# A hybrid decoder layer on eight cores: a new order of the steps, prefix values from weight slab 6 on, end groups of 256 columns, halved first slabs

## What was changed

- The order of slabs and steps is new: `hi` is slabs 6 and 7 (11 and 12 before) and its prefix products are spread over the slabs up to 14; `hf` is slabs 17 and 18 (13 and 14), with its prefix heads spread over the gate slabs up to 24; all the memory attention's steps come later; the `up` slabs follow the gate slabs of their branch group instead of alternating with them.
- A slab's `w_hi` buffer is given to the next slab in the order in which buffers are released, so a held slab doesn't hold up the ring. Extra raw buffers open from slabs 12, 20, 20 and 34 on (17, 17, 20 and 20 before). Some steps stand at other places on ScalarE and VectorE than on TensorE (`MOVED`).
- The prefix keys are transposed and reduced head by head (4 separate state banks), not tile by tile. The level of equal positions reads the gates directly, and the other levels of the recurrence's pairs compute only the halves they use.
- `o` and `out` run as three column groups (512, 256, 256), one after another over all k, each with its own sum and statistics; the first layer norm's rows are normalised and turned in four parts of 256 columns.
- Slabs 0 to 3 are loaded, split and multiplied in halves, and the memory's rows come in four parts from the same queue. Square roots' tables are asked for early by a one-column instruction (`root`).

```diff
 
-    chunks = [("memK", 2), ("memV", 2), ("sq", 2), ("hq", 2), ("kv", 1), ("mq", 2), ("hi", 2), ("hf", 2), ("hg", 2)]
-    chunks += [(n, 1 + (n[0] == "g")) for n in (
-        "gate_sw0", "up_sw0", "gate_sw1", "up_sw1", "gate_mx0", "up_mx0", "gate_hg0", "gate_mx1", "up_mx1", "up_hg0",
-        "gate_hg1", "up_hg1")]
-    chunks += [("o", KT // 2)] + [(f"ff{i}", 2) for i in range(NCH_FF)] + [("out", FT // 2)]
-    return chunks
+    chunks = [("memK", 2), ("memV", 2), ("sq", 2), ("hi", 2), ("kv", 1), ("hq", 2), ("mq", 2), ("hg", 2),
+              ("gate_sw0", 2), ("hf", 2), ("gate_sw1", 2), ("gate_mx0", 2), ("gate_mx1", 2), ("up_sw0", 1),
+              ("up_sw1", 1), ("up_mx0", 1), ("up_mx1", 1), ("gate_hg0", 2), ("gate_hg1", 2), ("up_hg0", 1),
+              ("up_hg1", 1)]
+    return chunks + [("o", KT // 2)] + [(f"ff{i}", 2) for i in range(NCH_FF)] + [("out", FT // 2)]
 
 
 CHUNKS = chunk_list()
@@ -65,61 +64,143 @@
 
...
+MORE_FROM = [12, 20, 20, 34]
+WARM_UP = 9
+PREV_AFTER = {1: [0], 2: [1], 4: [2, 3]}
+LATE_AT = [7, 9, 11, 12]
+OWN_AFTER = 2
...
-    "memK": [[("stats", "own"), ("inv", 4), ("norm", "own")], [("ev", "memK")]],
-    "memV": [[("xT", "own"), ("stats", 0), ("inv", 0)], [("norm", 0), ("ev", "memV")]],
-    "sq": [[], [("ev", "sq")]],
-    "hq": [[("xT", 0)], [("stats", 1), ("inv", 1), ("ev", "hq")]],
-    "kv": [[("kv_prev",), ("norm", 1), ("turn", "hq"), ("turn", "sq"), ("ev", "kv")]],
-    "mq": [[("turn", "kv"), ("stats", 2)], [("xT", 1), ("inv", 2), ("norm", 2), ("ev", "mq")]],
-    "hi": [[], [("pre_v", 0), ("ev", "hi"), ("xT", 2), ("stats", 3), ("inv", 3), ("norm", 3), ("pre_v", 1), ("turn", "mq"),
-           ("pre_v", 2), ("xT", 3), ("sw_scores",), ("pre_v", 3), ("sw_norm",), ("mx_scores",)]],
-    "hf": [[("mx_norm",)], [("sw_probs",), ("pre_f", 0), ("ev", "hf"), ("sw_values",), ("pre_f", 1), ("mx_probs",),
-           ("pre_g", 0), ("turn", "hf"), ("pre_g", 1), ("level", 0), ("level", 1), ("pre_f", 2), ("mx_values",),
-           ("pre_g", 2), ("pre_f", 3), ("pre_g", 3), ("pairs", 0)]],
-    "hg": [[("pre_k", 0), ("pre_k", 1), ("level", 2)], [("pre_state", 0), ("pre_k", 2), ("pairs", 1), ("level", 3),
-           ("pre_state", 1), ("pre_k", 3), ("ev", "hg")]],
-    "gate_sw0": [[("pre_state", 2), ("pre_state", 3), ("pairs", 2), ("level", 4)], [("pairs", 3), ("level", 5)]],
-    "up_sw0": [[("ev", "gate_sw0"), ("ev", "up_sw0"), ("pairs", 4), ("level", 6)]],
-    "gate_sw1": [[("pairs", 5)], [("ev", "gate_sw1")]],
-    "up_sw1": [[("pairs", 6), ("ev", "up_sw1")]],
-    "gate_mx0": [[], [("hg_out",), ("ev", "gate_mx0"), ("hg_norm",)]],
-    "up_mx0": [[("ev", "up_mx0")]],
-    "gate_hg0": [[], [("ev", "gate_hg0")]],
-    "gate_mx1": [[], [("turn_hg",)]],
-    "up_mx1": [[("ev", "gate_mx1"), ("ev", "up_mx1")]],
+    "memK": [[("std", 4, 5), ("ev", "memK"), ("stats", "own"), ("stats", 0)], [("inv", 4, 5), ("norm", "own"),
+              ("stats", 1)]],
+    "memV": [[("xT", "own"), ("std", 0, 2), ("inv", 0, 2), ("norm", 0)], [("ev", "memV")]],
+    "sq": [[], [("stats", 2), ("xT", 0)]],
+    "hi": [[("norm", 1), ("ev", "sq")], [("stats", 3), ("ev", "hi"), ("inv", 2, 4), ("turn", "sq")]],
+    "kv": [[("kv_prev",), ("ev", "kv"), ("std", 2, 4), ("pre_v", 0), ("norm", 2), ("turn", "kv")]],
+    "hq": [[("xT", 1), ("ev", "hq"), ("sw_scores",)], [("xT", 2), ("pre_v", 1), ("norm", 3)]],
+    "mq": [[("turn", "hq"), ("sw_norm",)], [("ev", "mq"), ("pre_v", 2), ("turn", "mq"), ("xT", 3)]],
+    "hg": [[("sw_probs",), ("mx_scores",)], [("pre_v", 3), ("mx_norm",), ("ev", "hg")]],
+    "gate_sw0": [[("sw_values",), ("mx_probs",)], [("ev", "gate_sw0")]],
+    "hf": [[("mx_values",), ("ev", "hf")], [("pre_f", 0), ("level", 0), ("turn", "hf")]],
+    "gate_sw1": [[("pre_g", 0), ("ev", "gate_sw1"), ("pairs", 0)], [("pre_f", 1), ("pre_g", 1), ("pre_k", 0),
+                  ("level", 1)]],
+    "gate_mx0": [[("pairs", 1)], [("pre_state", 0), ("pre_k", 1), ("pre_f", 2), ("pre_g", 2)]],
+    "gate_mx1": [[], [("pre_f", 3), ("level", 2), ("ev", "gate_mx0"), ("level", 3), ("ev", "gate_mx1")]],
+    "up_sw0": [[("pre_g", 3), ("pre_state", 1), ("pairs", 2), ("pairs", 3), ("root", 0), ("pre_k", 2),
+                ("pre_k", 3), ("pairs", 4)]],
+    "up_sw1": [[("pre_state", 2), ("ev", "up_sw0"), ("level", 4), ("pairs", 5), ("level", 5)]],
+    "up_mx0": [[("ev", "up_sw1"), ("level", 6), ("ev", "up_mx0"), ("pre_state", 3)]],
+    "up_mx1": [[]],
+    "gate_hg0": [[("pairs", 6), ("ev", "up_mx1"), ("hg_out",), ("hg_norm",), ("turn_keys",)], []],
+    "gate_hg1": [[("ev", "gate_hg0"), ("turn_hg",)], []],
     "up_hg0": [[("ev", "up_hg0")]],
-    "gate_hg1": [[], [("mix", 0)]],
-    "up_hg1": [[("ev", "up_hg1")]],
-    "o": [[("ev", "gate_hg1"), ("mix", 1)], [], [], [("turn_keys",), ("states",), ("ev", "o"), ("ln1",),
-          ("rest", SLABS["ff0"][1])]],
-    "ff0": [[("new_states",)], [("ev", "ff0")]],
+    "up_hg1": [[("mix", 0), ("states",), ("ev", "up_hg1")]],
+    "o": [[("root", 1), ("mix", 1), ("ev", "gate_hg1"), ("new_states",)], [("ev", "o0")], [("ev", "o1")], [
+           ("ev", "o2"), ("ln1",), ("rest", 40)]],
...
     "ff9": [[], [("ev", "ff9"), ("hid", 8)]],
     "ff10": [[], [("ev", "ff10"), ("hid", 9)]],
-    "out": [[("hid", 10)], [], [], [], [], [], [], [], [], [], [("ev", "out")]],
...
+GROUPS = [(0, 512), (512, 256), (768, 256)]
+
+
+def column_groups(n_k):
+
+    pieces, at = [[] for _ in range(n_k // 2)], 0
+    for n, (_, width) in enumerate(GROUPS):
+        for k in range(n_k):
+            pieces[at // SLAB].append((n, k, at % SLAB, width))
+            at += width
+    return pieces
+
+
+PIECES = {"o": column_groups(KT), "out": column_groups(FT)}
+
+
...
+IN_HALVES = 4
+LAST_STEP = {"hi": ("pre_v", 3), "hf": ("pre_f", 3), "kv": ("kv_prev",)}
+
+
 def schedule():
 
...
+    ends = {LAST_STEP.get(step[1], step): [] for step, u in work}
+    for step, u in work:
...
-
-
-SCHEDULE = schedule()
+    steps = [("init",), ("memx", 0), ("split", 0), ("rest", 0), ("memx", 1), ("memx", 2), ("split", 1), ("rest", 1),
+             ("memx", 3), ("bounds",)]
+    hi, free, wanted, released = {0: 0, 1: 1}, list(range(2, NHI)), [], []
+
+    def splits():
+        while wanted and free:
+            v = wanted.pop(0)
+            hi[v] = free.pop(0)
+            steps.extend(step for step in (("split", v), ("rest", v)) if step not in placed)
+
+    for step, u in work:
+        wanted += [u + 2] if u + 2 < N_SLABS else []
+        splits()
+        assert u in hi, step
+        for s in [step] + AFTER.get(step[1], [[]] * 9)[step[2]]:
+            steps.append(s)
+            for v in ends.get(s, []):
+                free.append(hi[v])
+                released.append(v)
+            splits()
+    return steps, [hi[u] for u in range(N_SLABS)], released
+
+
+SCHEDULE, HI, RELEASED = schedule()
+
+
+MOVED = {
+    "act": {
+        ("split", 32): ("split", 31),
+        ("pre_k", 3): ("level", 4),
...
+        ("hid", 2): ("split", 49),
+        ("ev", "gate_hg1"): ("split", 35),
+        ("hid", 10): ("root", 2),
+        ("split", 27): ("pre_f", 3),
+        ("split", 34): ("rest", 33),
+        ("split", 33): ("split", 32),
+        ("split", 3): ("std", 4, 5),
+    },
+    "dve": {
+        ("rest", 63): ("ev", "ff10"),
+        ("rest", 29): ("pre_state", 3),
+        ("hid", 8): ("rest", 63),
+        ("pre_g", 0): ("split", 21),
+    },
+    "pool": {},
+}
+
+
+def engine_order(engine):
+
+    order = list(SCHEDULE)
+    for step, before in MOVED[engine].items():
+        order.remove(step)
+        order.insert(order.index(before) + 1, step)
+    return order
+
+
+ORDER = {engine: engine_order(engine) for engine in MOVED}
+
...
-MORE_FROM = [17, 17, 20, 20]
-WARM_UP = 9
-PREV_AFTER = {2: [0], 3: [1], 4: [2, 3]}
-LATE_AFTER = 6
+LAST_BANK = {"memK": "memK1", "memV": "memV1", "hf": "pre_f_3", "hi": "pre_v_3", "kv": "kv_prev", "o": "o2", "out": "out2"}
...
-        more = [mkt0, mkt0 + 4 * SLAB, mt0, mt0 + 4 * SLAB]
-        assert more[1] + 4 * SLAB <= place["at"]
+        more = [mt0 + 4 * SLAB, mkt0, mkt0 + 4 * SLAB, mt0]
+        assert more[2] + 4 * SLAB <= place["at"]
...
+                    n_k = 2 * len(slabs)
+                    for n, k, at, width in PIECES[name][i]:
+                        if name == "out" and n == 0 and k % 2 == 0:
+                            pe.wait_ge(S["hid_lo"], k // 2 + 1)
+                        bank = take(f"{name}{n}") if k == 0 else bank_of(f"{name}{n}")
+                        hi, lo = (w[:].rearrange("p a n -> p (a n)")[:, at:at + width] for w in (wh, wl))
+                        mm = three(bank[0:T, 0:width], xh[:, k, :], xl[:, k, :], hi, lo, k == 0, k == n_k - 1)
+                        if k == n_k - 1:
+                            done(mm, f"{name}{n}")
+                    if SLAB_END[u][0] == "inner":
                         mm.then_inc(slab_used, 1)
...
-                    for h in range(4):
```

(138 more changed lines are left out.)

334 lines of the change are left out of this document (154 added, 180 removed).

## The computation

```python
xp, xs = layer_norm(x_prompt), layer_norm(x_sample)
mk, mv = split(mem_prompt @ w_mem_kv)
def decoder_layer(x, ...):
    sq, sk, sv, hq, hf, hi, hg, mq, gl = split(x @ w_in)
    o_sw = window_attention(sq, sk, sv, window=128, sinks, alibi)      # 8 query heads, 2 kv heads
    f = lb + (1 - lb) * sigmoid(hf)                                    # forget gates
    S_t = diag(f_t) S_{t-1} + (1 - f_t) v_t^T;  o_t = S_t^T silu(hq_t) # v = hi, 4 heads of 128 x 128
    o_h = rms_norm(o) * silu(hg)
    o_m = memory_attention(mq, mk, mv)                                 # 256 memory rows, 4 heads
    mix = g0 * (o_sw @ w_up_sw) + g1 * (o_h @ w_up_hg) + g2 * (o_m @ w_up_mx)   # g = sigmoid(gl)
    h = layer_norm(ALPHA * x + mix @ w_o)
    y = layer_norm(ALPHA * h + (silu(h @ w_gate) * (h @ w_up)) @ w_ffn_out)
```

## Baseline

| what | value |
|---|---|
| median of 3 runs | 352.58 us (351.26 to 364.19) |
| profiled execution, its own time | 353.75 us |
| its span, slowest core (core 3) | 351.9 us |
| spans of the eight cores | 342.0 to 351.9 us |
| PE busy | 316.2 us (90%) |
| DVE busy | 251.2 us (71%) |
| ACT busy | 203.9 us (58%) |
| POOL busy | 53.5 us (15%) |
| moved by DMA | 84.01 MB, mean 239 GB/s |
| chain that ended last | PE 60%, DMA 16%, ACT 10%, DVE 8%, issue 4% |

### One profiled run, no edit

The page is one execution under the profiler, slowest core; times in us unless marked ns, Lnnn a source line. Parts: engine busy times, 40 slices in busy tenths (PEclk is TensorE's granted clock), DMA queues, the critical chain, the costliest instruction groups (busy, mean ns, idle before and its releaser), DMA issues.

```text
span 351.9 us, 4111 instructions; the slowest of 8 cores (342.0 to 351.9 us)
## 1 busy us (share of the span) xinstructions
PE 316.2 (90%) x1550; PEld 213.8 (61%) x1550; DVE 251.2 (71%) x257; ACT 203.9 (58%) x237; POOL 53.5 (15%) x74
## 2 busy tenths in 40 slices
PE   8669989788997998989999889997999999999991
PEld 3459847556874577967755456555566666655560
DVE  0367575767325433775689998998999999998766
ACT  1345688677544622036555777655676776665750
POOL 3000010010001000755799300001100000000000
PEclk9888999898996999999999999998799999999996
DMA  7999999970001100291999999999999999999801
GB/s 100 296 347 280 346 274 313 339 261 2 0 0 44 77 0 2 52 366 49 305 326 320 335 335 348 332 335 342 326 385 305 321 339 332 340 346 346 345 4 34
DMA packets 14264, 84.01 MB, mean 239 GB/s; under 512 B 1823, under 2 KB 2957, under 8 KB 5156
## 3 DMA queue, kind: packets, MB, share of 16 engines
q1 hardware_dynamic: 12772, 80.00, 67.8%
q0 software_dynamic: 1040, 2.64, 2.4%
q10 hardware_dynamic: 432, 1.11, 1.5%
HBM read 82.72 MB, written 1.15 MB: 238 GB/s over the span
## 4 chain that ended last, share of the span: by engine, by line
PE 60%; DMA 16%; ACT 10%; DVE 8%; issue 4%; SPq 0%; DVEq 0%; ACTq 0%
PE bank L462 18%; PE bank L464 17%; PE bank L463 17%; DMA w_raw<-in_weights 16%; ACT w_hi L942 4%; DVE w_lo L1234 3%; ACT prev_x L1007 2%; DVE bn_stats L1165 1%; PE bank L642 1%; PE bank L605 1%; PE bank L607 1%; PE bank L752 1%; PE bank L556 1%; ACT own_x L1007 1%; DVE x_rows L1178 1%
## 5 line engine op out<-in xcount | busy, mean ns | idle before, releaser
L1234 DVE TENSOR_TENSOR w_lo<-w_raw,w_hi 128x2048 fp32r<-128x2048 f32 (+1 forms) x72 | 166.7, 2330 | 36.5 <-ACT w_hi L942 35.5
L942 ACT ACTIVATE w_hi<-w_raw 128x2048 fp32r<-128x2048 f32 (+1 forms) x73 | 136.6, 1888 | 39.4 <-DMA w_raw<-in_weights 39.3
L462 PE MATMUL bank<-w_hi,own_lo 128*72 128x512 f32 (+1 forms) x104 | 42.2, 406 | 7.0 <-DVE w_lo L1234 5.8
L463 PE MATMUL bank<-w_lo,own_hi 128*72 128x512 f32 (+1 forms) x104 | 41.2, 396 | 0.0
L464 PE MATMUL bank<-w_hi,own_hi 128*72 128x512 f32 (+1 forms) x104 | 41.0, 395 | 0.0
L462 PE MATMUL bank<-w_hi,h_lo 128*72 128x512 f32 x88 | 36.0, 409 | 0.3 <-ACT w_hi L942 0.3
L463 PE MATMUL bank<-w_lo,h_hi 128*72 128x512 f32 x88 | 35.6, 404 | 0.0
L464 PE MATMUL bank<-w_hi,h_hi 128*72 128x512 f32 x88 | 35.5, 404 | 0.0
L462 PEld LDWEIGHTS bank<-w_hi,own_lo 128*72 128x72 f32 x104 | 15.2, 146 | 18.0 <-issue 9.7
L464 PEld LDWEIGHTS bank<-w_hi,own_hi 128*72 128x72 f32 x104 | 15.2, 146 | 9.2 <-issue 1.1
L463 PEld LDWEIGHTS bank<-w_lo,own_hi 128*72 128x72 f32 x104 | 15.3, 147 | 7.4 <-issue 0.8
(11 more groups left out here) (282 smaller groups left out, 569.8 us busy)
## 6 DMA issues: line engine op xcount, KB each, us to landing
w_raw<-in_weights SPq DMA_DIRECT2D x71, 1024.0 KB, 18.6
prev_rows<-in_x_prev SPq DMA_DIRECT2D x3, 512.0 KB, 23.8
w_raw<-in_weights SPq DMA_DIRECT2D x2, 512.0 KB, 12.5
mem_raw<-in_mem_T ACTq DMA_DIRECT2D x2, 512.0 KB, 13.1
ln_w_rows<-in_ln_w POOLq DMA_DIRECT2D x3, 288.0 KB, 8.9
ln_b_rows<-in_ln_b POOLq DMA_DIRECT2D x3, 288.0 KB, 11.4
sample_mem_kT<-in_mem_kT_s SPq DMA_DIRECT2D x1, 512.0 KB, 7.8
sample_mem_v<-in_mem_v_s SPq DMA_DIRECT2D x1, 512.0 KB, 9.4
```

The source lines that it names most:

```text
L462: pe.matmul(out, al, bh, start=start, stop=False, skip_group_check=True)
L463: pe.matmul(out, ah, bl, start=False, stop=False, skip_group_check=True)
L942: return act.activation(dst, src, ACT.Copy)
L1234: dve.tensor_tensor(WL[SLOT[u]][:, k, :], RAW[SLOT[u]][:, k, :], f32(WH[u % NHI][:, k, :]), ALU.subtract).then_inc(w_lo, 1)
```

## Measured

Faster: a run takes 2.6% less time than it did.

| | before | changed |
|---|---|---|
| median of all runs | 352.94 us (4 runs) | 349.18 us (4 runs, 343.63 to 355.7) |
| ratio of the times | 1 | 0.9743, 95% interval [0.9695, 0.979] |
| span of the profiled execution, slowest core (core 3 in both) | 351.9 us | 341.8 us |
| spans of the eight cores | 342.0 to 351.9 us | 331.9 to 341.8 us |

By the ratio the kernel is faster by 2.6%: about 9 us, where 19 were forecast.

A forecast was written before the change was run, and what follows sets the result against it. The prediction took the kernel as bound late by the DMA's pace per slab and in the middle by held slabs stopping the ring. Savings of 10, 8 and 2 us less 1 us gave 19 us less: 333 us, range 318 to 347.

The forecast's parts named there:

- The middle: the held slabs stop the DMA while TensorE is dense: From 80 to 90 and 120 to 140 us, held value and gate slabs leave DMA 1 or 2 GB/s, PE 94 to 96% busy.
- early prefix values win PE time before 80 us, 10 us: Prefix value work starts while early slabs stream, pulling PE work into the stretch before 80 us: an estimated 10 us saved.
- Late, each slab passes at the pace of its 1 MB, about 3.2 us: From 270 to 300 us, the DMA, 99% busy at 330 GB/s, was said to pass a slab in about 3.2 us.
- a fuller ring wins 8 us: More slabs done and buffered when the late regime begins were to save 8 us.
- The cap: Limit on the late gain: VectorE, busy 28.48 of 30 us, can go only 5% faster than the DMA.
- The 75 us gap of the DMA: Middle stretch with held slabs: some 75 of the 100 us that the span has beyond the traffic's time.
- the traffic's 250 us: Whole kernel: moving its 84 MB at 335 GB/s would need about 250 us.
- At the end the first sum and half of the second leave: 2 us: In the tail, the first sum (0.70 us), its statistics (0.69 us) and half the second pair leave, saving 2 us.
- The earlier layer norm saves next to nothing: At the layer norm, starting earlier was to save next to nothing, as the DMA keeps running under it.
- Small waits of the finer order cost 1 us: Small waits of the finer interleaving were charged at 1 us against the gains.

## Looking back

### Why the forecast had the direction and the gain twice too large

The main cause of the outcome is that TensorE's own work and its waits for other engines set this kernel's time, not the DMA: with 51 MB moved in place of 84 the kernel before took 353.4 us, against 352.6. So only TensorE's waits could be won. About half of the gain comes from moving the prefix value products to where TensorE had waited: with the values' slabs back at 11 and 12, the steps beside them placed to suit and all else as changed, the kernel took 348.2 us, against 343.5 with them early and about 352.5 before. Point by point:

- **The middle: the held slabs stop the DMA while TensorE is dense; early prefix values win PE time before 80 us, 10 us.** That early values fill idle time of TensorE was right, and shown by the run just named, but the term was twice too high and its place too narrow. "Dense" was read from busy time alone: from 80 to 90 us TensorE was busy 9.59 of 10 us, but at a granted clock of 0.83. The wins lie from 60 to 120 us: on the slowest core TensorE idled 7.9 us there at a mean granted clock of 0.89, and 1.2 us at 0.98 after. From the first own product to `o` that core gained 7.4 us (182.7 to 175.3). Of the whole 9 us the early values are 4.7 (2.8 to 6.3 by the lowest and the highest of three runs).
- **Late, each slab passes at the pace of its 1 MB, about 3.2 us, and a fuller ring wins 8 us.** This is the step that failed: the DMA's pace was taken for the stage's. The figure came from the DMA's rate in a stretch where it was 99% busy, but TensorE hardly waited for it there: the 33 slabs of `ff` and `out` took 97.8 us on the slowest core, 2.96 us each and not 3.2. They need 94.3 to 94.9 us at TensorE's own pace, which is what all cores show once half of each slab is left out, and before they took 94.6 to 98.0. At 0.23 us a product of 512 columns, twelve a slab make 2.8 us. So at most 3.4 us were to be had, on the slowest cores, and the changed kernel has them (97.8 to 94.4 us), with the DMA's share still at 1.00. The cap was looked for on VectorE, where TensorE, busy 29.69 of 30 us from 270 to 300 us, was nearer.
- **The 75 us gap of the DMA, named as most of what the span has beyond the traffic's 250 us.** The gap is real, and no run found it to cost anything by itself. With half of the data left out of 63 of the 72 slabs the kernel before took 352.6 to 356.1 us, no less than with all of it (ratio 1.0041, interval 1.0011 to 1.0071). TensorE's three waits from 60 to 120 us stayed as long as they were (1.83, 2.96 and 3.12 us on one core, where another had 1.82, 2.92 and 3.12 before), and 2 to 3.5 us that the slowest cores won in `ff` and `out` went to a wait of 2.4 to 3.2 us for keys that GpSimd scales. With the values' slabs late the DMA rested again from 87 to 113 us, and TensorE waited for no slab meanwhile. The gap alone, with all else as it was, was not tried.
- **At the end the first sum and half of the second leave: 2 us.** The end got shorter by 0.7 us, and TensorE gives it back: groups of 256 columns cost 0.5 us more in `o` and as much in `out`, and with two groups of 512 the kernel takes 342.9 us, no more.
- **The earlier layer norm saves next to nothing.** It saved nothing: from the first product of `o` to the first of `ff` it is 19.0 us by the median of the cores in place of 18.4, and 20.3 in place of 18.7 on the slowest, with a granted clock of 0.84 from 220 to 240 us.
- **Small waits of the finer order cost 1 us.** Their length is not the cost: from 180 to 215 us the slowest core idles 2.3 us (2.8 before). But its mean clock is 0.90 there where it was 1.00, by an estimate from these two figures up to 3.5 us of a 35 us stretch. That the finer order brings this lower clock was not tried.

The halved first slabs aren't on the path: the first product with the own rows starts at 44.1 us, and at 44.3 before. That was read from the traces and not tried alone. About half of the gain, 4.3 us, comes from what stays when the values are late. Up to 3.4 us of it can be the late stage of the slowest cores, which reaches the floor in that kernel too (94.5 to 95.2 us); how the rest divides among the memory attention's later place, the freer ring of high buffers and the shorter levels of the recurrence was not tried. For the last there is a sign: before, TensorE waited 2.3 to 2.8 us on four cores, though not on the slowest, for the keys that GpSimd scales, and in the changed kernel on none.

### What to carry to other kernels

A DMA that is 100% busy over a ring of buffers (here at 334 GB/s) may only be filling the ring: before taking its rate as the pace of a stage, divide the stage's time on the fastest core by the tiles, and compare it with the sum of TensorE's start-to-start spacings. In a kernel whose TensorE is 90% busy the most that a reordering can win is TensorE's idle time and the clock lost behind it; list those waits with their times and ask for each what was ready to fill it. When an experiment undoes a part of an order, look in its trace for waits that the undoing itself has made: here one such wait of 8.06 us, and the steps beside it, doubled the effect. And when an engine is made faster and nothing is won, compare the waits of every core: here the next wait, for GpSimd, was already there on four cores of the kernel before.

### What the runs showed of the hardware

- A wait of TensorE can cost more than its length. With the values' slabs late and the steps beside them badly placed, an idle of 8.06 us was followed by some 5 us in which products of 512 columns started 0.43 us apart in place of 0.23. The granted clock was 0.50 from 87 to 92 us, which is the lower of the two levels, 1.2 GHz in place of 2.4. The Trainium skill ("TensorE: Matmul & The Clock Gate", section "What's actually happening") tells of just these two states, and by that page's section "HAM oscillation — how this bites in real kernels" waits between bursts of products bring the lower one; the trace agrees.
- A low clock followed a much shorter wait too. In the changed kernel, core 3 idles 2.04 us ahead of the recurrence's output products, in a stretch of short products, and the next stretch has half the clock throughout:

```profile
190.00:195.00 5.00, 2.96 (x21) 1.87 (x19) 4.54 (x5) 3.20 (x2) 0.00 (x0) 0.99 1.00 311
195.00:200.00 5.00, 5.00 (x18) 2.02 (x16) 0.00 (x0) 0.00 (x0) 0.00 (x0) 0.50 0.99 319
```

- Length alone doesn't decide it: in the kernel before, core 4 waited 2.79 us at 173 us, between dense products, and its granted clock stayed at 1.00 from 170 to 185 us:

```profile
173.36 0.74 PE L752 MATMUL bank<-decayed_q,decayed_k 128*72 128x72 f32 x8 [2.79 <-POOL decayed_k L910]
180.00:185.00 5.00, 5.00 (x25) 3.10 (x24) 4.96 (x4) 2.91 (x2) 4.92 (x3) 1.00 1.04 326
```

- Eight cores that run the same instructions differed in the late stage by 3.4 us (94.6 to 98.0) in the kernel before, at a DMA share of 1.00, and by 0.6 us (94.3 to 94.9) with half of each slab left out. In the changed kernel they differ by 0.4 us (94.4 to 94.8) at the same share of 1.00, so the share alone doesn't make them unequal.
